# Seven modulation rows: their matrix-vector products move from VectorE to GpSimd

## What was changed

The products, their sum over the eight chunks of 128 rows and the addition of the bias are now done by GpSimd, in pieces of 512 columns (four turns to a row). Each turn loads four tiles of two chunks, multiplies each by its two columns of `cs`, adds them up in a tree, and adds the piece of the accumulator that holds the bias. VectorE's feed-forward loop no longer has the modulation steps, and its two loops of two turns become one of four. TensorE waits for one count per finished row (`mod_done`) in place of the count of steps. The sum over the partitions, the store and the two accumulators stay.

```diff
@@ modulation sums, TensorE
             def mod_sums(r):
-                pe.wait_ge(mod_used, 4 + MOD_STEPS * (r + 1))
+                pe.wait_ge(mod_done, r + 1)
@@ VectorE
-            def modulation(r, i, steps):
-
-                acc = mod_acc[r % 2][:, bass.ds(i * D, D)]
-                for k in steps:
-                    dve.wait_ge(mod_used, i * KC + (MOD_STEPS * r + k + 4))
-                    dve.wait_ge(mod_landed[k % 4], i * 32 + (64 * r + 16 * (k // 4 + 1)))
-                    dve.scalar_tensor_tensor(out=acc, in0=mod_w[k % 4], scalar=cs[:, k:k + 1], in1=acc,
-                                             op0=ALU.mult, op1=ALU.add).then_inc(mod_used, 1)
-
-            def slab(n, s, i=None, r=None):
+            def slab(n, s, i=None):
                 q = 2 * (NSLAB * n + s)
-                k = 0 if s % 2 else 4
...
                 hidden(q, i)
-                if r is not None:
-                    modulation(r, i, (k, k + 1))
...
                 hidden(q + 1, i)
-                if r is not None:
-                    modulation(r, i, (k + 2, k + 3))
...
             def ffn(n):
                 slab(n, 0)
-                for x in range(2):
-                    r = 2 * n + x if 2 * n + x < len(MODS) else None
-                    if r is not None:
-                        dve.wait_ge(mod_b, 16 * (r + 1))
-                    with cur.loop(dve, (NSLAB - 3) // 4, 6) as i:
-                        slab(n, 4 * x + 1, i, r)
-                        slab(n, 4 * x + 2, i, r)
+                with cur.loop(dve, (NSLAB - 3) // 2, 6) as i:
+                    slab(n, 1, i)
+                    slab(n, 2, i)
@@ GpSimd, mod_columns(r)
-                v = w[:, c0:c0 + MODW].rearrange("(k p) (j n) -> j k p n", p=P, n=D)
+                v = w[:, c0:c0 + MODW].rearrange("(k p) (j n) -> j p k n", p=P, n=BANK)
                 tile = mod_acc[r % 2]
                 if r > 1:
                     pool.wait_ge(mod_out[r % 2], 16 * (r // 2))
                 pool.memset(tile, 0.0).then_inc(mod_chain, 1)
-                pool.wait_ge(mod_chain, r + 1)
+                pool.wait_ge(mod_chain, 41 * r + 1)
                 pool.dma_start(tile[0:1, :], b[c0:c0 + MODW].unsqueeze(0)).then_inc(mod_b, 16)
-                with pool.Fori(0, MODW // D) as j:
-                    for k in range(KC):
-                        pool.wait_ge(mod_used, j * KC + (MOD_STEPS * r + k + 1))
-                        pool.sem_inc(mod_seen, 1)
-                        pool.dma_start(mod_w[k % 4], v[j, k]).then_inc(mod_landed[k % 4], 16)
+                pool.wait_ge(mod_b, 16 * (r + 1))
+
+                def until(s, value):
+
+                    pool.wait_ge(s, value)
+                    pool.sem_inc(mod_seen, 1)
+
+                with pool.Fori(0, MODW // BANK) as j:
+                    for t in range(4):
+                        pool.dma_start(mod_w[t].rearrange("p (k n) -> p k n", k=2), v[j, :, 2 * t:2 * t + 2])\
+                            .then_inc(mod_landed[t], 16)
+                    for t in range(4):
+                        until(mod_landed[t], j * 16 + (64 * r + 16))
+                        w = mod_w[t].rearrange("p (k n) -> p k n", k=2)
+                        pool.tensor_tensor(w, w, cs[:, 2 * t:2 * t + 2].unsqueeze(2).to_broadcast([P, 2, BANK]),
+                                           ALU.mult).then_inc(mod_chain, 1)
+                        if t % 2:
+                            until(mod_chain, j * 10 + (41 * r + (3 if t == 1 else 6)))
+                            pool.tensor_tensor(mod_w[t - 1], mod_w[t - 1], mod_w[t], ALU.add).then_inc(mod_chain, 1)
+                    until(mod_chain, j * 10 + (41 * r + 7))
+                    pool.tensor_tensor(mod_w[0], mod_w[0], mod_w[2], ALU.add).then_inc(mod_chain, 1)
+                    until(mod_chain, j * 10 + (41 * r + 8))
+                    pool.tensor_tensor(mod_sum, mod_w[0][:, 0:BANK], mod_w[0][:, BANK:D], ALU.add).then_inc(mod_chain, 1)
+                    pool.tensor_copy(mod_bias, tile[:, bass.ds(j * BANK, BANK)]).then_inc(mod_chain, 1)
+                    until(mod_chain, j * 10 + (41 * r + 10))
+                    acc = tile[:, bass.ds(j * BANK, BANK)]
+                    pool.tensor_tensor(acc, mod_sum, mod_bias, ALU.add).then_inc(mod_chain, 1)
+                    until(mod_chain, j * 10 + (41 * r + 11))
+                pool.sem_inc(mod_done, 1)
```

More of the change, by code:

```diff
@@ L208 @@
 MODW = 2048
-MOD_STEPS = MODW // D * KC
 NORMED = ["ffn0", "mix_a", "ffn1", "kv", "mix_b", "ffn3"]
@@ L359, in build @@
         gn_t = [mix_t[:, 0:BANK], mix_t[:, BANK:D]]
+        mod_sum, mod_bias = mix_t[:, 0:BANK], mix_t[:, BANK:D]
         mods = nc.dram_tensor("mod_rows", (len(MODS), MODW), F32, kind="Internal").ap()
@@ L421, in build @@
         mod_landed = [sem(f"mod_landed{i}") for i in range(4)]
-        mod_used = sem("mod_used")
+        mod_done = sem("mod_done")
         mod_pe = sem("mod_pe")
@@ L2340, in _ @@
             dve.wait_ge(in_landed, 48)
-            dve.wait_ge(cs_set, 1)
-            dve.sem_inc(mod_used, 4)
             transposes("ffn0", xt_r, "ffn1_0")
```

## The computation

```python
cs = jax.nn.silu(c)
for l in range(DEPTH):                       # DEPTH = 2
    mod = cs @ ada_w[l] + ada_b[l]           # 1024 x 6144 each
    sh_m, sc_m, gt_m, sh_f, sc_f, gt_f = jnp.split(mod, 6, axis=-1)
    ...
    if l == 0:
        shift, scale = jnp.split(cs @ kv_ada_w + kv_ada_b, 2, axis=-1)   # 1024 x 2048
```

## Baseline

| | |
|---|---|
| time, median of 3 (lowest to highest) | 2,686.05 us (2,680.95 to 2,694.86) |
| the profiled execution, its own time | 2,680.95 us |
| its span in the profile | 2,679.3 us |
| PE busy | 2,411.9 us (90%) |
| DVE busy | 1,310.2 us (49%) |
| ACT busy | 717.0 us (27%) |
| POOL busy | 157.0 us (6%) |
| modulation products on DVE (L2023), 112 of them | 61.5 + 46.1 + 20.6 + 17.6 = 145.8 us |
| loads of modulation weights (L2753), 512 KB each | 6.5 us from issue to landing (median of those to wks, 20 to 160 us) |
| one slab of the first feed-forward | 16.9 us (the pair of splits begins at 87.98 and again at 104.90 us) |

### Profiler output for the unedited kernel

The page is one execution under the profiler, slowest core; times in us unless marked ns, Lnnn a source line. Parts: engine busy times, 40 slices in busy tenths (PEclk is TensorE's granted clock), DMA queues, the critical chain, the costliest instruction groups (busy, mean ns, idle before and its releaser), DMA issues. The chain is left out here.

```text
span 2679.3 us, 40492 instructions
## 1 busy us (share of the span) xinstructions
PE 2411.9 (90%) x16128; PEld 1702.8 (64%) x16128; DVE 1310.2 (49%) x2077; ACT 717.0 (27%) x1022; POOL 157.0 (6%) x250
## 2 busy tenths in 40 slices
PE   7999989999998899999977998999778879998985
PEld 6998789989997799844874433333267653343331
DVE  6864478746875575544564222222266552222213
ACT  4333433334333443212211111111133521111111
POOL 1100001000110010010330000000000000000000
PEclk9999889999998899989997999999988989999998
DMA  7865238754873175443004999999943159999995
GB/s 304 310 246 189 77 121 312 276 188 176 312 273 125 64 295 200 158 143 120 19 6 149 396 423 423 424 424 424 421 148 125 43 225 422 423 424 423 424 423 236
DMA packets 110155, 690.75 MB, mean 258 GB/s; under 512 B 15744, under 2 KB 17088, under 8 KB 35152
## 3 DMA queue, kind: packets, MB, share of 16 engines
q1 hardware_dynamic: 88704, 618.10, 58.5%
q0 software_dynamic: 20320, 70.85, 7.3%
q10 hardware_dynamic: 1008, 0.06, 0.0%
HBM read 687.85 MB, written 1.11 MB: 257 GB/s over the span
## 5 line engine op out<-in xcount | busy, mean ns | idle before, releaser
L727 PE MATMUL bank<-ring,B 128*64 128x512 f32 (+1 forms) x1728 | 548.2, 597 | 61.0 <-DMA ring<-in_moe_wgate 61.0
L1972 DVE TENSOR_TENSOR ring_r<-ring,B_r 128x2048 fp32r<-128x2048 f32 x184 | 417.7, 2289 | 269.9 <-ACT B_r L1537 269.7
L727 PE MATMUL bank<-B_r 128*128 128x512 f32 (+1 forms) x1992 | 533.9, 354 | 13.0 <-DVE B L2253 5.3
L1537 ACT ACTIVATE B_r<-ring 128x2048 fp32r<-128x2048 f32 x184 | 347.1, 1911 | 289.5 <-PE bank L727 287.5
L727 PEld LDWEIGHTS bank<-B_r 128*128 128x128 f32 x1992 | 345.5, 193 | 109.0 <-issue 57.0
L727 PE MATMUL bank<-xt_r,B_r 128*128 128x256 f32 x1408 | 399.9, 284 | 8.6 <-DVE ring_r L1972 6.6
L727 PE MATMUL bank<-xt_r,ring_r 128*128 128x256 f32 x1408 | 398.8, 283 | 0.0
L727 PEld LDWEIGHTS bank<-ring,B 128*64 128x64 f32 (+1 forms) x1728 | 183.7, 143 | 326.3 <-issue 316.3
L727 PE MATMUL bank<-B 64*64 64x64 f32 (+7 forms) x2528 | 244.6, 289 | 39.4 <-DMA rows<-in_moe_wup 19.4
L727 PEld LDWEIGHTS bank<-xt_r,B_r 128*128 128x128 f32 x1408 | 269.9, 192 | 10.9 <-issue 9.4
L727 PEld LDWEIGHTS bank<-xt_r,ring_r 128*128 128x128 f32 x1408 | 270.0, 192 | 0.0
(11 more groups left out here) (342 smaller groups left out, 2836.1 us busy)
## 6 DMA issues: line engine op xcount, KB each, us to landing
ring<-in_moe_wgate SPq DMA_DIRECT2D x128, 1024.0 KB, 23.3
rows<-in_moe_wup SPq DMA_DIRECT2D x64, 1024.0 KB, 24.7
wks<-in_moe_wdown SPq DMA_DIRECT2D x64, 1024.0 KB, 23.0
ring<-in_ffn_w_gate SPq DMA_DIRECT2D x44, 1024.0 KB, 4.9
ring<-in_ffn_w_up SPq DMA_DIRECT2D x44, 1024.0 KB, 7.5
ring<-in_ffn_w_down SPq DMA_DIRECT2D x44, 1024.0 KB, 7.4
wks<-in_ada_w POOLq DMA_DIRECT2D x72, 512.0 KB, 6.2
ring<-in_moe_wup SPq DMA_DIRECT2D x32, 1024.0 KB, 22.7
```

The lines of the kernel that those rows point to most:

```text
L727: ins = pe.matmul(out, lhsT, rhs, start=start, stop=stop, skip_group_check=True)
L1537: act.activation(hi, ring[:, slot, :], ACT.Copy).then_inc(sp_hi, 1)
L1972: dve.tensor_tensor(ring_r[:, slot, :], ring[:, slot, :], f32(hi), ALU.subtract).then_inc(sp_lo, 1)
```

## Timing with the edit

Slower: a run takes 0.76% more time than it did.

| | before | changed |
|---|---|---|
| time, median (lowest to highest), 10 runs each | 2,686.65 us (2,677.07 to 2,697.03) | 2,705.19 us (2,697.97 to 2,737.83) |
| ratio changed to before, with its 95% interval | | 1.0076 (1.0053 to 1.0099) |
| the profiled execution, its own time / its span | 2,680.95 / 2,679.3 us | 2,710.22 / 2,708.5 us |
| PE, DVE, POOL busy | 2,411.9, 1,310.2, 157.0 us | 2,420.0, 1,444.2, 858.6 us |

The ratio sets 42 fast executions of the changed kernel (median 2,707.09 us) against those of the kernel before; the slow execution of 2,737.83 us, which the median of ten includes, is left out of it.

The account below looks back on a forecast made before the run. TensorE was taken to set the feed-forward pace, with GpSimd's finished rows as the new deadline. The time before, 2,686, plus 50 (row 1), 10 (later rows) and 5 (stalls) gave about 2,750 us, range 2,685 to 2,850 us.

Parts of the forecast that it names:

- VectorE's products buy almost nothing when they leave: Feed-forward stages: TensorE sets the pace, so the 145.8 us of modulation products leaving VectorE gain almost nothing.
- The two engines block each other: GpSimd's loop beside VectorE's splits and casts: mutual blocking makes a turn 38 us, against 28 us once VectorE stands still.
- Row 1 is ready at 340 us and TensorE stands 50 us: GpSimd finishes modulation row 1 at about 340 us, TensorE wants it at 288.5 us: some 50 us of standing.
- the forecast 28: GpSimd's loop with VectorE standing still: 28 us a turn, 18.6 us of arithmetic and about 9 us of loads.
- Another 10 us from the chain of later rows: Rows after row 1, at most one ahead: lateness mostly shifts, adding perhaps 10 us before the last feed-forward.
- The forecast's other side: Blocking costs little: 28 us a turn, row 1 ready at 260 us, TensorE never stopped, 2,670 us; chance of faster 0.1.
- VectorE's waits behind GpSimd cost 5 us: VectorE held up behind GpSimd's operations, no place given: perhaps 5 us of added stalls.

## Afterwards

### Why the prediction had the direction and mis-sized its terms

The main cause. The change costs 0.76% (interval 0.53 to 0.99%), and what costs it is GpSimd's arithmetic, which reads SBUF and so holds up VectorE at the places where TensorE waits for VectorE. With GpSimd's loads kept and its arithmetic left out, the kernel took 2,684.27 us, ratio 0.9994 to the kernel before; with the arithmetic replaced by fills that read nothing, 2,684.76 us, ratio 0.9988. In the profiles TensorE idled 267.4 us before, 288.5 us in the changed kernel, 267.0 and 265.9 us in these two. With all the work kept and GpSimd only held idle through the first attention (the stretch from TensorE's sum of row 1 to the next normalisation), TensorE's idle time there was 10.7 us, as before, in place of 18.5 us, and it took 80.0 us in place of 91.1 us. The profile of the changed kernel also has 8.1 us of longer busy time of TensorE, which is another matter (below).

Point by point.

- "VectorE's products buy almost nothing when they leave": right. TensorE had waited once, 6.6 us, for the weight split (VectorE's 128x2048 subtraction), and with products on neither engine the time was that of before within its interval (0.9977 to 1.0012).
- "The two engines block each other": right, and larger in number than in cost. The weight split went from 2,289 to 2,963 ns, the 128x256 subtraction on the hidden values from 425 to 1,308 ns. The Trainium skill, SBUF — State Buffer, "Who interferes with whom", says that a VectorE instruction with two SBUF inputs contends with a GpSimd instruction that reads SBUF, and not with one that only writes it. The trace agrees: split 2,289 ns beside fills, 2,963 ns beside products and sums. VectorE's product with one input in PSUM took 412 ns against 417 ns before.
- "Row 1 is ready at 340 us and TensorE stands 50 us": wrong, and the main error, the term mis-sized being the turn of GpSimd's loop (a quarter of a row). It was put at 38 us beside the splits, of which 9 us loads, and each row's set-up at 9 us. Measured: row 0's four turns took 132.5 us (23.76 to 156.3), 33.1 us each, row 1's 123.4 us (161.43 to 284.8), 30.8 us each; the set-ups 7.8 and 4.8 us. A turn that VectorE hardly met (319.08 to 343.10 us) took 24.0 us against the forecast 28: its arithmetic took 18.5 us, as forecast (18.6), but the first product came 4.5 us after the first load was issued, not 9. In the turn that began at 54.27 us, beside the splits, that was 6.9 us, and the arithmetic took 26.8 us, so blocking added 8.3 us where 10 were forecast. Eight turns of 32 us in place of 38, and 5 us less of set-up, end row 1 at 284.8 us, and TensorE came at 296.5 us: a term of 50 us became zero. It was a small difference of two large sums, each a few tens of us uncertain.
- "Another 10 us from the chain of later rows": did not come either; no wait of TensorE names a finished row. Such a wait appeared, 7.88 us for row 3, only when GpSimd was held idle through the first attention. The forecast's other side had the rows in time, but put the blocking at little and the time at 2,670 us.
- "VectorE's waits behind GpSimd cost 5 us": too small, and it is the main part of the outcome. In the profiled pair TensorE idles 25.3 us more up to the last row and 21.1 us more over the span, and the medians differ by 18.5 us. The forecast gave neither a place nor a working for them. Inside the first feed-forward, where VectorE has slack, they do cost almost nothing (2 us in 190). They cost between the feed-forwards: ahead of a normalisation TensorE waits for a chain of small VectorE operations, one behind the other. One addition of 128x2 went from 0.16 to 1.72 us, the sums of squares ahead of a normalisation from 0.69 to as much as 2.35 us, and TensorE's wait for one normalisation from 3.61 to 10.63 us. Attention with its projection, 80 us, grew by 11.1 us, of which 7.8 us are idle time of TensorE.
- Two errors of opposite sign, 60 us too much for late rows and some 14 us too little for blocking, gave 2,750 us for a measured 2,705 us. The direction held, for another reason than the one with the largest price.

What stays open: 8.1 us of the profile's difference are longer busy time of TensorE. In the softmax part of the first attention VectorE's operations kept their length and TensorE's busy time still rose from 23.62 to 25.94 us, at a granted clock of 0.71 in place of 0.80, means over times at the full level of 2.4 GHz and the half level of 1.2 GHz. Just before, TensorE had waited 5.0 us for the first exponentials, against 3.0 us. But that wait is not needed for it: with GpSimd doing fills TensorE waited 3.0 us, as before, and the softmax part ran at 0.66, 28.4 us busy. The three kernels in which GpSimd stood idle there or only loaded had 0.80. Whether a busy GpSimd brings the lower clock, or it differs from one execution to the next, is not shown: there is one profile of each, and over ten executions the kernel with fills was not slower than the one before (interval 0.9963 to 1.0013), although its profiled execution lost 8.4 us in that stretch.

### What to carry to other kernels

Work moved to an idle engine is not free if the two engines hold each other up. Ask of each VectorE operation on the path whether it reads two SBUF operands while GpSimd reads too, and price the hold at up to a whole GpSimd instruction (here 1.9 to 2.4 us), however small the VectorE operation: the additions of 128x2 lost 1.56 us at worst. Here the place to look was not the long stage with slack but the joints between stages, where the same hold fell through to TensorE. And before moving work off an engine, check that its leaving shortens anything: here 145.8 us of it had cost nothing.

### What the runs showed of the hardware

- For operations with two inputs the hold goes by where the inputs lie, not by size: `TENSOR_TENSOR` 128x2 in SBUF 160 ns alone and up to 1,724 ns; `TENSOR_TENSOR` 128x256 with one PSUM input 417 and 412 ns; `SCALAR_TENSOR_TENSOR` X<-bank,X 128x512 691 ns in both kernels.
- A cast with one SBUF input was lengthened by both kinds of GpSimd work, 298 to 966 ns beside products and 473 ns beside fills. The same section of the Trainium skill's page on SBUF says that casts can enter a mode that takes two ports and then contend with GpSimd; these numbers agree.
- The scaling in the normalisation behind the first attention (`TENSOR_SCALAR` 128x1024, one tile and one column from SBUF) took 2.39 us beside a GpSimd addition, against 0.75 us before.
- GpSimd's prices when nothing holds it: product of 128x1024 by a broadcast column 1.89 us, addition of two 128x1024 tiles 2.4 us, copy of 128x512 0.61 us, fill of 128x1024 0.96 us.
- The granted clock in the softmax part of the first attention was lower in the two profiles in which GpSimd worked through it (0.71 with products, 0.66 with fills, 0.80 in the other three); unexplained.
